# Sample attention of a decoder trunk: queries as stationary operand, one transposing step more, and later sums in banks of their own

### What does this kernel compute?

```python
def _stick_break_block(q_blk, q_pos, keys, vals, k_pos, bias):
    z = jnp.einsum('bqhd,bkhd->bhqk', q_blk, keys).astype(jnp.float32) * (HEAD_DIM ** -0.5)
    z = z + bias.astype(jnp.float32)[None, :, None, None]
    mask = k_pos[None, :] < q_pos[:, None]
    log_stay = jnp.where(mask, jax.nn.log_sigmoid(-z), 0.0)
    between = lax.cumsum(log_stay, axis=3, reverse=True) - log_stay
    a = jnp.where(mask, jnp.exp(jax.nn.log_sigmoid(z) + between), 0.0)
    return jnp.einsum('bhqk,bkhd->bqhd', a.astype(vals.dtype), vals)
...
        pk = cache_k[j][page_table].reshape(Bn, -1, N_HEADS, HEAD_DIM)
        pv = cache_v[j][page_table].reshape(Bn, -1, N_HEADS, HEAD_DIM)
```

### What was edited?

The queries of a sequence, laid out with zeros (QZ, 32 columns per matmul), become the stationary operand, and the transposed page (128 columns) the moving one. Eight matmuls of a page write to four groups of 32 rows of one spare bank (two matmuls add up in each group), so scores come out with heads and tokens on the partitions. ScalarE copies this 128x128 tile to ZT, and two further matmuls against columns of the identity turn it and spread it over the two score banks, as before. The two halves of a page's transposition are put apart in the program, around the turned scores of the page before last and the scores of the last page. VectorE fills and zeroes QZ before the first page. The sums of all later blocks for the last block go to banks 2 and 3, between value pages, and VectorE adds the two sums afterwards.

```diff
         NPG = NB * NPAGE
+        def spare(m):
+            return 0 if m < NB else 4
         def seq_of(m):
             return m % NB, NPAGE - 1 - m // NB
...
         QB = sb("QB", [P, KT, 2, NS_TOK], F32, w1_at + 12 * D)
         SZ = sb("SZ", [P, 3, D], F32, w3_at)
         KTP = sb("KTP", [P, NPAGE, KT, P], F32, w2_at)
+        QZ = QF[:, :, 0:2 * P].rearrange("p k (b c) -> p k b c", b=NB)
+        ZT = QF[:, 0:2, 2 * P:3 * P]
+        TURNS = [e for m in range(NPG + 1) for e in ((m, 0), (m - 1, "s"), (m, 1))
+                 if (0 <= e[0] if e[1] == "s" else e[0] < NPG)]
+        nth_turn = {e: n + 1 for n, e in enumerate(TURNS)}
         XS = nc.dram_tensor("x_spill", (P, KT, T), F32, kind="Internal").ap()
...
                                    skip_group_check=True)
                 mm.then_inc(snew, 1)
-                def page_turned(m):
-                    pe.wait_ge(page_full[m % 4], 16 * (m // 4 + 1))
+                def page_turned(m, hh):
+                    if hh == 0:
+                        pe.wait_ge(page_full[m % 4], 16 * (m // 4 + 1))
+                    if m:
+                        pe.wait_ge(kt_free, nth_turn[m - 1, hh])
+                    for q in range(4):
+                        k = 4 * hh + q
+                        mm = pe.transpose(ps[:, 6 + hh, q * P:(q + 1) * P], PG[:, m % 4, k * P:(k + 1) * P], ident[:])
+                    mm.then_inc(kt_full, 1)
+                def page_scores(m):
+                    b, _ = seq_of(m)
+                    pe.wait_ge(kt_free, nth_turn[m, 1])
+                    if m == NB:
+                        pe.wait_ge(sw, 1)
+                    for a in range(2):
+                        for g in range(4):
+                            mm = pe.matmul(ps[32 * g:32 * g + 32, spare(m), 0:P], QZ[:, 2 * g + a, b, :], KTP[:, m % 2, 2 * g + a, :],
+                                           start=(a == 0), stop=(a == 1), skip_group_check=True)
+                    mm.then_inc(kt_full, 1)
+                def scores_turned(m):
+                    b, j = seq_of(m)
+                    pe.wait_ge(kt_free, nth_turn[m, "s"])
                     for hh in range(2):
-                        if due(2 * m + hh - 1):
-                            pe.wait_ge(kt_free, 2 * m + hh - 1)
-                        for q in range(4):
-                            k = 4 * hh + q
-                            mm = pe.transpose(ps[:, 6 + hh, q * P:(q + 1) * P], PG[:, m % 4, k * P:(k + 1) * P], ident[:])
-                        mm.then_inc(kt_full, 1)
-                def page_scores(m):
-                    b, j = seq_of(m)
-                    pe.wait_ge(kt_free, 2 * m + 2)
-                    for k in range(KT):
-                        bank, cols = 2 * j + k // 4, slice(b * NT, b * NT + NT)
-                        out = ps[:, bank, k % 4 * P:k % 4 * P + P].rearrange("p (r c) -> p r c", r=2)
-                        mm = pe.matmul(out[:, :, cols], KTP[:, m % 2, k, :], QB[:, k, :, cols],
+                        bank = 2 * j + hh
+                        out = ps[:, bank, :].rearrange("p (h c) -> p h c", c=NS_TOK)[:, :, b * NT:b * NT + NT]
+                        mm = pe.matmul(out, ZT[:, m % 2, :], ident[:, 64 * hh:64 * hh + 64].rearrange("p (h t) -> p h t", t=NT),
                                        start=(bank not in opened), stop=True, skip_group_check=True)
                         opened.add(bank)
                     mm.then_inc(kt_used, 1)
...
                     rows = NS_TOK if q == 2 else P
                     return q, [(ps[0:rows, (4, 2, 0)[n] + hh, :], slice(512 * hh, 512 * hh + 512)) for hh in range(2)]
-                def sums_of_later(n):
-                    q, parts = halves(n)
-                    pe.wait_ge(szb, n + 1)
-                    for out, cols in parts:
+                def sums_of_later():
+                    pe.wait_ge(szb, 2)
+                    for out, cols in halves(1)[1]:
                         pe.matmul(out, nones[0:NS_TOK, :], SZ[0:NS_TOK, 2, cols], start=False, stop=True, skip_group_check=True)
-                        if q == 0:
-                            pe.matmul(out, nones[:], SZ[:, 1, cols], start=False, stop=True, skip_group_check=True)
+                def sums_of_all_later():
+                    pe.wait_ge(sw, 2)
+                    for hh in range(2):
+                        cols = slice(512 * hh, 512 * hh + 512)
+                        pe.matmul(ps[:, 2 + hh, :], nones[0:NS_TOK, :], SZ[0:NS_TOK, 2, cols], start=True, stop=True,
+                                  skip_group_check=True)
+                        mm = pe.matmul(ps[:, 2 + hh, :], nones[:], SZ[:, 1, cols], start=False, stop=True, skip_group_check=True)
+                    mm.then_inc(snew, 1)
                 def sums_within(n):
...
                                        skip_group_check=True)
                     mm.then_inc(pages_used, 1)
-                for m in range(NPG + 1):
+                for m in range(NPG + 2):
                     if m < NPG:
-                        page_turned(m)
-                    if m >= 1:
+                        page_turned(m, 0)
+                    if m >= 2:
+                        scores_turned(m - 2)
+                    if 1 <= m <= NPG:
                         page_scores(m - 1)
+                    if m < NPG:
+                        page_turned(m, 1)
                     if m == NPG // 2 - 1:
                         sums_within(0)
-                    if m == NPG // 2 + 2:
-                        sums_of_later(1)
-                    if m == NPG - 2:
+                    if m == NPG // 2 + 3:
+                        sums_of_later()
+                    if m == NPG - 1:
                         sums_within(1)
                 for h in range(NH):
                     r, c = 64 * (h % 2), h // 2 * NS_TOK
...
                     pe.matmul(ps[r:r + HD, 6, c:c + NS_TOK], VT[0:NS_TOK, 4, h * HD:(h + 1) * HD],
                               SE[0:NS_TOK, 2, sc(h):sc(h) + 64], start=(h < 2), stop=True, skip_group_check=True)
                 pe.wait_ge(sa, 2)
-                for m in range(4):
-                    page_values(m)
-                sums_of_later(2)
+                page_values(0)
+                page_values(1)
+                sums_of_all_later()
+                page_values(2)
+                page_values(3)
                 sums_within(2)
                 for m in range(4, NPG):
                     if m == NPG // 2:
...
                     act.wait_ge(sw, n + 1)
                     act.activation(e, e, ACT.Exp).then_inc(sa, 1)
-                for m in range(NPG):
-                    for hh in range(2):
-                        act.wait_ge(kt_full, 2 * m + hh + 1)
-                        if due(m - 1):
-                            act.wait_ge(kt_used, m - 1)
-                        copy(KTP[:, m % 2, 4 * hh:4 * hh + 4, :], ps[:, 6 + hh, :].rearrange("p (g c) -> p g c", g=4))\
-                            .then_inc(kt_free, 1)
+                for m, part in TURNS:
+                    act.wait_ge(kt_full, nth_turn[m, part])
+                    if due(m - 1):
+                        act.wait_ge(kt_used, m - 1)
+                    if part == "s":
+                        copy(ZT[:, m % 2, :], ps[:, spare(m), 0:P]).then_inc(kt_free, 1)
+                        continue
+                    copy(KTP[:, m % 2, 4 * part:4 * part + 4, :], ps[:, 6 + part, :].rearrange("p (g c) -> p g c", g=4))\
+                        .then_inc(kt_free, 1)
+                    if part == 0:
+                        continue
                     if m == 1:
                         sample_soft(0)
                     if m == NPG // 2:
                         sample_weights(0)
-                    if m == NPG // 2 + 2:
+                    if m == NPG // 2 + 3:
                         sample_soft(1)
                 sample_weights(1)
                 sample_soft(2)
...
                         take(k // 4 - 1)
                 dve.wait_ge(cum_done, PIECES)
+                dve.memset(QZ[:], 0.0)
                 dve.memset(QB[:], 0.0).then_inc(av_read, 1)
                 dve.wait_ge(av_read, KT + 1)
+                for a in range(2):
+                    for r, rr in HEADS:
+                        dve.tensor_copy(QZ[rr, a:KT:2, :, 16 * a + NT * r:16 * a + NT * r + NT],
+                                        QF[rr, a:KT:2, NP_TOK:T].rearrange("p k (b t) -> p k b t", b=NB))
                 dve.tensor_copy(QB[0:HD, :, 0, :], QF[0:HD, :, NP_TOK:T])
                 dve.tensor_copy(QB[HD:P, :, 1, :], QF[HD:P, :, NP_TOK:T]).then_inc(av_read, 1)
                 def with_bias(out, bank, rows):
                     for a in range(2):
+                        half = ps[0:rows, bank + a, :]
                         ins = dve.tensor_tensor(out[:, 512 * a:512 * a + 512].rearrange("p (k c) -> p k c", k=KT),
```

(21 more changed lines are left out.)

### What did one profiled run look like?

How to read it: one execution, slowest core, us unless ns; L and a number is a source line. 1 busy time by engine, 2 the same in 40 slices (tenths; PEclk the granted TensorE clock), 3 DMA queues, 4 the chain that set the end, 5 groups by cost and what they waited for, 6 DMA issues and landing times.

```text
span 3728.5 us, 76467 instructions
## 1 busy us (share of the span) xinstructions
PE 3464.8 (93%) x33328; PEld 3208.5 (86%) x33328; DVE 1560.3 (42%) x2170; ACT 1275.8 (34%) x2012; POOL 366.6 (10%) x700
## 2 busy tenths in 40 slices
PE   6998999989789999999799599898999989899998
PEld 5997999979449889999698588787999979899997
DVE  3435443241451254432735744355443254354422
ACT  2224443222542244432524232224443222344432
POOL 1000000000122000000002533200000000000000
PEclk9999999999995899999699799899999999999999
DMA  6555223353103342233432000114223353222221
GB/s 205 146 146 159 82 81 106 96 175 97 63 16 109 99 146 84 81 111 90 136 110 69 10 15 21 30 53 142 85 79 98 105 162 108 72 62 84 79 82 59
DMA packets 450295, 350.01 MB, mean 94 GB/s; under 512 B 14700, under 2 KB 417148, under 8 KB 449644
## 3 DMA queue, kind: packets, MB, share of 16 engines
q1 hardware_dynamic: 440432, 310.94, 28.1%
q0 software_dynamic: 9008, 32.98, 2.8%
q10 hardware_dynamic: 608, 2.36, 0.2%
HBM read 333.44 MB, written 12.79 MB: 93 GB/s over the span
## 4 chain that ended last, share of the span: by engine, by line
PE 84%; DVE 7%; issue 4%; ACT 2%; DMA 2%; POOL 1%; POOLq 0%; ACTq 0%; SPq 0%; DVEq 0%
PE ps L600 60%; PE ps L942 7%; PE ps L866 3%; PE ps L867 2%; PE ps L868 2%; PE ps L666 2%; PE ps L695 1%; DMA raw<-in_ada_w 1%; PE ps L728 1%; PE ps L611 1%; PE ps L793 1%; PE ps L740 1%; DVE XMf L1930 1%; DVE O L1715 1%; PE ps L719 1%
## 5 line engine op out<-in xcount | busy, mean ns | idle before, releaser
L1664 DVE TENSOR_TENSOR SL<-raw,SH 128x1024 fp32r<-128x1024 f32 x408 | 499.9, 1225 | 1507.7 <-ACT SH L1268 1507.7
L1268 ACT ACTIVATE SH<-raw 128x1024 fp32r<-128x1024 f32 x408 | 432.5, 1060 | 1587.1 <-PE ps L600 1356.7
L600 PE MATMUL ps<-Uh,SH 128*128 128x288 f32 x3744 | 806.1, 297 | 1.5 <-DVE GP L2161 1.1
L600 PE MATMUL ps<-Uh,SL 128*128 128x288 f32 x3744 | 801.5, 296 | 0.0
L600 PE MATMUL ps<-Ul,SH 128*128 128x288 f32 x3744 | 801.4, 296 | 0.0
L600 PEld LDWEIGHTS ps<-Uh,SH 128*128 128x128 f32 x3744 | 602.2, 189 | 18.4 <-issue 16.8
L600 PEld LDWEIGHTS ps<-Ul,SH 128*128 128x128 f32 x3744 | 603.1, 189 | 0.0
L600 PEld LDWEIGHTS ps<-Uh,SL 128*128 128x128 f32 x3744 | 603.1, 189 | 0.0
L600 PE MATMUL ps<-Hh,SH 128*128 128x288 f32 x1792 | 390.9, 300 | 2.4 <-DVE Hl L1917 2.4
L600 PE MATMUL ps<-Hl,SH 128*128 128x288 f32 x1792 | 384.0, 296 | 0.0
L600 PE MATMUL ps<-Hh,SL 128*128 128x288 f32 x1792 | 383.9, 296 | 0.0
(11 more groups left out here) (406 smaller groups left out, 4678.5 us busy)
## 6 DMA issues: line engine op xcount, KB each, us to landing
raw<-in_ada_w SPq DMA_DIRECT2D x176, 512.0 KB, 4.4
raw<-in_f_w_gu SPq DMA_DIRECT2D x176, 512.0 KB, 3.8
raw<-in_f_w_down SPq DMA_DIRECT2D x64, 448.0 KB, 3.8
raw<-in_a_w_in SPq DMA_DIRECT2D x48, 512.0 KB, 5.2
raw<-in_f_w_down SPq DMA_DIRECT2D x32, 512.0 KB, 4.2
raw<-in_b_w_qkv SPq DMA_DIRECT2D x24, 512.0 KB, 4.6
raw<-in_r_w_rkv SPq DMA_DIRECT2D x24, 512.0 KB, 4.3
PRE<-in_ada_w SPq DMA_DIRECT2D x4, 2048.0 KB, 25.4
```

What stands on the lines that cost most here:

```text
L600: mm = pe.matmul(ps[:, b + h, 0:TH], w, a[:, k, h * TH:(h + 1) * TH], start=on, stop=off)
L1268: copy = lambda out, in_: act.activation(out, in_, ACT.Copy)
L1664: dve.tensor_tensor(SL[:, m.mod(2)], raw[:, n.mod(4)], SH[:, m.mod(2)].bitcast(F32), ALU.subtract)\
```

### How long did it take before?

| | before |
|---|---|
| time, median of 3 runs | 3719.11 us (3715.48 to 3720.2) |
| profiled execution: its own time, and its span | 3730.22 us, 3728.5 us |
| TensorE busy (matmul), share of the span | 93% |
| VectorE, ScalarE, GpSimd busy | 42%, 34%, 10% |
| TensorE on the chain that ended last | 84% |
| score matmuls of the key pages, first to last start | 1120.3 to 1201.2 us |
| the last value page's end, read by VectorE from | 1240.59 us |
| granted clock of TensorE, whole execution | 0.948 |

### What did the forecast say?

TensorE, at half clock, was taken to bound the sample attention. Cheaper pages less about 4 us of set-up and waiting gave 3704 us at half clock, about 3678 at full; likeliest 3684 us, range 3668 to 3707.

### Faster or slower?

Run time went down by 0.87%.

The changed kernel takes 3688.57 us (median of 4 runs, 3686.24 to 3690.6) against 3719.65 us of the kernel before in the same comparison: a ratio of 0.9913, 95% interval 0.9901 to 0.9925, 31.1 us less. The profiled execution of the changed kernel took 3690.6 us (span 3688.9 us, granted clock 0.957 over the whole span).

A forecast was written before the change was run, and what follows sets the result against it.

The forecast's parts named there:

- The gain and its cause: Sample attention's key pages: clock more likely than not stays high, page 1.9 to 2.3 us, stretch about 40 us shorter.
- What the stationary queries add at equal clock: Key-page scores: 16 records with 32-column weights take 0.5 to 0.7 us a page, 0.9 to 1.3 at half clock.
- the modulation matmuls: Line 666, the nearest row for 32-column weights in four row groups: 128 records in about 10.1 us, 79 ns each.
- ScalarE's third copy: Key pages: ScalarE's added copy hides behind the interleaved transposes.
- the set-up of QZ: Ahead of the first page: zeroing twice 0.92 us, copies perhaps 1 us; with about 1 us last-page wait, 4 us lost.
- The reason given for the clock: Key pages: TensorE mostly loads weights before, moves columns most of the time afterwards, so its clock likely stays high.
- The later sums: Tail of the sample attention: moving the sums leaves TensorE's work as it is; a higher clock may return some us.
- the 3678 us given for full clock: Whole kernel: time of about 3678 us if TensorE's clock is full over the key pages.
- The case for slower: Key-page scores: four row groups don't overlap, scores 3.4 us, page 6.0 us, about 3739 us; slower by over 0.2% 0.05.
- 3704 us at half clock: Whole kernel: time if key pages stay at half clock, each page 1.2 to 1.5 us less, 17 to 21 us over 14.

### Why was the prediction right, and where it was not?

**The gain and its cause: right.** It was said that a page takes 5.02 us because TensorE runs at half clock there and loads 128-column weights to move 16 columns, that the likeliest case is a clock that stays high, a page of 1.9 to 2.3 us and a stretch about 40 us shorter, and 3684 us in all. Measured: granted clock 1.00 over the pages, 1.98 us a page, 41.75 us less in the stretch, 3688.57 us (0.9913 of before). The main cause of the gain is TensorE's clock: the kernel before, given no part of the change but score matmuls that move 128 columns instead of 16 over the same weight loads, kept the clock at 1.00, took 2.66 us a page and 3684.76 us in all, 35.8 us under the kernel before.

**What the stationary queries add at equal clock: little.** The scores of a page were put at 0.5 to 0.7 us by the modulation matmuls, which also load 32-column weights for four groups of 32 output rows; they took 0.57 us, against 1.69 us with page tiles as weights and 16 columns at full clock, and 1.79 us with 128. That the range held has some luck in it. It came from 79 ns a record, a stretch of 10.1 us divided by its 128 modulation records; but other matmuls and a wait lie in that stretch too, and where 64 of these records run alone they take 3.66 us, 57 ns each. Half of that would have given 0.46 us a page, below the range and below the measured 0.57 us. ScalarE's third copy hides for the most part, as was said: TensorE stood idle for 2.3 us in all behind ScalarE's copies. With the turning (0.39 us) a page is 1.98 instead of 2.66 us, and the stretch 41.75 instead of 49.03 us. By the traces these 7.3 us are given back: 3.35 us to the set-up of QZ ahead of the first page (the prediction said about 3, and another for the last page), and 3.7 us in a longer tail (42.12 us against 38.39 in the widened kernel; 41.09 with the old sums put back, so that the later sums are not all of it). So the widened kernel of before and the whole change end within 4 us of each other.

The swap itself is one that the Trainium skill describes (TensorEngine Tiling (Array Packing), "When to Use Tiling", the stationary-streaming swap with column tiling: a small moving operand becomes the stationary one, with fourfold column tiling at 32 columns). In this case's trace the four groups overlap: 36 ns a record, where 128 columns one after another would take an estimated 116 ns by the 465 ns of the sums' records of 512 columns.

**The reason given for the clock: half right.** It was that TensorE would move columns most of the time instead of loading weights. With more columns alone the clock did stand at 1.00. But stationary queries that move only 16 keys a page kept it too: 0.95 over 32 us, 3685.44 us instead of the 3708 us expected had it fallen. What was slow before is then the page as it stood, almost two thirds of it (3.23 of 5.02 us) loads of 128-column weights with 16 columns behind each; in these runs either cure was enough (for the second, the interleaved order may be what helped instead of the shorter loads; no run separates them). What a page of the new form costs at half clock was not run for a whole stretch. An estimate from turning, 0.75 us at half and 0.39 at full clock, is twice 1.98 us, some 4 us a page, so that the cheaper work alone would have gained about 1 us a page, some 14 us over 14 slow pages, less the set-up.

**The later sums: wrong.** The step that failed is that moving them leaves TensorE's work as it is, and that the tail, from the end of the scores to the output projection, may even return some us. It seems to have been counted on: 3719 us less 40 for the pages and plus 4 for the set-up is 3683 us, so the 3678 us given for full clock hold some 5 us of a shorter tail. The tail took 42.12 us instead of 41.39. The work is the same, but its new order costs time: with all four value pages ahead of the sums again, and nothing else altered, the changed kernel took 3683.48 us instead of 3687.81, and the runs of the two do not overlap. So the second part of the change costs about 4 us of what the first gained. With the old banks as well it took 3682.34 us, on another occasion; the new sums alone in the kernel before made it 3723.95 instead of 3720.84 us, with an interval that reaches to no difference.

How the order costs this is shown only in part. The traces of the two orders differ by 2.3 us in the tail (42.26 and 39.94 us). Before, the sums of later blocks and those within the block stood together, 8 and then 2.75 us, and the 128 records of value pages behind them ran at a clock of 1.00, in 3.90 us. The change puts two value pages of 8 columns a matmul between them; these took 3.59 us and the sums behind them 3.78 us, all at 0.50, in both traces of the changed kernel. After that the two traces part. In one the clock stayed at 0.50 in the 22 us that followed. In the other it rose as the sums ended, 128 records took 4.17 us, and TensorE then stood idle for 2.74 us until the next value pages were loaded: the tail was 42.12 us there and 42.26 us in the first, so the faster clock brought almost nothing. With the four value pages first, the sums within the block took 3.46 us at 0.53 and the 128 records behind them 4.39 us, much as in that other trace: the clock behind the sums is not what sets the two orders apart there.

**The case for slower** was that the matmuls for the four groups of output rows do not overlap, with 3.4 us for a page's scores at half clock, 6.0 us a page and 3739 us. At full clock that would be 1.7 us; the scores of a page took 0.57 us, so the groups overlap.

**Open.** The traces of the sample attention differ by 37.7 us and the medians by 31.1; the rest of the program, identical in both, varies by up to 12 us between executions, and no run separates the two. The 3684 us forecast were a value between 3704 us at half clock and 3678 us at full, and not the sum of the terms that came true (3683 us by its own figures, some 3682 us by the traces). That it lies within 5 us of the time is in part luck. Open too are some 2 of the 4.3 us between the two orders of the sums.

### What carries over to other kernels?

Look at the granted clock of a stretch before its busy share. Here TensorE was busy without a gap at half clock, and two different rewrites of the same stretch had it at full clock: one that moved more columns per weight load (49.03 instead of 83.50 us) and one with shorter loads in another order (41.75 us). When work is moved to fill a wait, time the old order beside the new one: here the move cost 4 us. And take the clock of a stretch from more than one trace before an order of matmuls is priced by it: two traces of one kernel differed, and where the clock was up, the wait for the next load took back what it gave.

### What did the runs show of the hardware that was not expected?

More work was faster: the same weight loads with 128 instead of 16 columns behind each took 35.8 us off the kernel. The profile counted TensorE busy for 25.00 of 25.00 us in the slow stretch, at a granted clock of 0.50. The Trainium skill says (TensorE: Matmul & The Clock Gate, "What's actually happening") that the gate follows how busy the engine has been recently; the profile's rows show a full engine at half clock here, so the busy share of the rows does not tell the clock, and the measurement decides. Behind the sums of the tail the clock was not the same from one execution of a kernel to the next: 0.50 over 22 us of value pages in one trace of the changed kernel, 0.91 over the first 4.17 us of them in another, with 42.26 and 42.12 us for the tail.
